# Second attention of a two-block transformer: ScalarE copies the next pair of query rows ahead of the transposed weights

**Trace summary.** One profiled execution on the slowest core, in us unless ns is written; L12 is line 12 of the kernel. 1 busy time (PEld: TensorE's weight loads), 2 busy tenths in 40 slices (PEclk: granted clock), 3 DMA queues, 4 the chain that ended last, 5 costly groups with the idle time before them and its releaser, 6 DMA issues.

```text
span 1523.0 us, 23786 instructions
## 1 busy us (share of the span) xinstructions
PE 1464.4 (96%) x9390; PEld 1211.1 (80%) x9390; DVE 864.5 (57%) x1256; ACT 611.0 (40%) x768; POOL 515.9 (34%) x380
## 2 busy tenths in 40 slices
PE   6999998999999999999999999999999999999999
PEld 5887877898888888889776898888888897777667
DVE  7777777477656660155576676556620273565741
ACT  3555563353232222136555342232221355554541
POOL 3000004205545554532211244545453533422222
PEclk9999999999999999999999999999999999999999
DMA  8412121503232223232202113232323222321111
GB/s 226 123 71 71 70 80 43 212 2 111 84 108 91 102 85 123 96 111 84 83 29 83 56 56 111 83 110 83 110 83 110 97 84 83 116 82 70 70 56 56
DMA packets 22592, 137.24 MB, mean 90 GB/s; under 512 B 2488, under 2 KB 4840, under 8 KB 7280
## 3 DMA queue, kind: packets, MB, share of 16 engines
q1 hardware_dynamic: 17280, 124.79, 23.1%
q10 hardware_dynamic: 5232, 11.32, 3.0%
HBM read 131.89 MB, written 4.21 MB: 89 GB/s over the span
## 4 chain that ended last, share of the span: by engine, by line
issue 41%; PE 38%; POOL 15%; DVE 3%; ACT 1%; DVEq 1%; DMA 0%; ACTq 0%; POOLq 0%; SPq 0%
PE pair L482 12%; PE pair L483 11%; PE pair L484 11%; POOL WL L446 8%; POOL WL L455 6%; PE pair L1070 1%; PE pair L1057 1%; PE pair L989 1%; PE pair L1047 1%; ACT WH L1177 1%; DMA RAW<-stream 0%; DVE PL L2189 0%; DVE SY L1843 0%; DVE SS L1850 0%; DVEq L1874 0%
## 5 line engine op out<-in xcount | busy, mean ns | idle before, releaser
L446 POOL TENSOR_TENSOR WL<-RAW,WH 128x512 fp32r<-128x512 f32 x240 | 327.5, 1397 | 490.8 <-ACT WH L1177 490.8
L482 PE MATMUL pair<-AH,WH 128*128 128x512 f32 (+1 forms) x1240 | 474.2, 382 | 14.6 <-POOL WL L446 11.6
L483 PE MATMUL pair<-AL,WH 128*128 128x512 f32 (+1 forms) x1240 | 463.1, 373 | 0.0
L484 PE MATMUL pair<-AH,WL 128*128 128x512 f32 (+1 forms) x1240 | 463.1, 373 | 0.0
L1177 ACT ACTIVATE WH<-RAW 128x2048 fp32r<-128x2048 f32 x108 | 206.5, 1913 | 468.9 <-PE pair L484 455.3
L455 POOL TENSOR_TENSOR WL<-RAW,WH 128x512 fp32r<-128x512 f32 x136 | 188.2, 1415 | 497.6 <-ACT WH L1177 497.6
L482 PEld LDWEIGHTS pair<-AH,WH 128*128 128x128 f32 x1240 | 233.7, 188 | 63.4 <-POOL WL L446 12.0
L484 PEld LDWEIGHTS pair<-AH,WL 128*128 128x128 f32 x1240 | 233.6, 188 | 42.3
L483 PEld LDWEIGHTS pair<-AL,WH 128*128 128x128 f32 x1240 | 233.8, 189 | 40.5 <-issue 1.9
L1990 DVE TENSOR_SCALAR CA<-pair,PAR 128x512 f32<-128x512 f32 x88 | 67.3, 805 | 146.6 <-PE pair L484 143.7
L482 PE MATMUL pair<-GH,WH 128*128 (+2 forms) x416 | 149.5, 359 | 0.1
(11 more groups left out here) (247 smaller groups left out, 1892.9 us busy)
## 6 DMA issues: line engine op xcount, KB each, us to landing
RAW<-stream SPq DMA_DIRECT2D x115, 1024.0 KB, 4.9
H<-x_t SPq DMA_DIRECT2D x3, 1024.0 KB, 9.1
bias_rows<-ROWS ACTq DMA_DIRECT2D x1, 2048.0 KB, 24.5
BIAS<-bias_rows ACTq DMA_DIRECT2D x1, 2048.0 KB, 7.8
FBC<-forget_rows ACTq DMA_DIRECT2D x4, 512.0 KB, 3.7
out<-H ACTq DMA_DIRECT2D x8, 256.0 KB, 2.0
H<-x_t SPq DMA_DIRECT2D x2, 512.0 KB, 6.8
CON<-consts ACTq DMA_DIRECT2D x1, 513.5 KB, 4.4
```

The costliest lines, as they stand in the source:

```text
L446: pool.tensor_tensor(WL[w][:, part], RAW[raw][:, part], WH[w][:, part].bitcast(F32), ALU.subtract).then_inc(w_lo, 1)
L482: pe.matmul(out_, wh, xh, start=start, stop=False, skip_group_check=shared)
L483: pe.matmul(out_, wh, xl, start=False, stop=False, skip_group_check=shared)
L484: return pe.matmul(out_, wl, xh, start=False, stop=stop, skip_group_check=shared)
```

**Old kernel.**

| | before |
|---|---|
| time, median of 3 | 1528.21 us (1528.11 to 1528.39) |
| the profiled execution's own time | 1524.92 us |
| its span in the profile | 1523.0 us |
| TensorE busy | 1464.4 us, 96% of the span |
| VectorE busy | 864.5 us, 57% |
| ScalarE busy | 611.0 us, 40% |
| GpSimd busy | 515.9 us, 34% |
| the attention that the change touches | about 713 to 826 us of the span |

**Reference program.**

```python
def swa_sink_mixer(h, k, v, w_q, sinks, bias, mask, w_out):
    q = (h @ w_q).reshape(B, nb, SW_WINDOW, SW_KV_HEADS, SW_GROUP, SW_HEAD_DIM)
    ...
    logits = jnp.einsum('bntgrd,bnsgd->bngrts', q, kk).astype(jnp.float32) * scale
    logits = logits + bias...
    logits = jnp.where(mask[None, :, None, None], logits, -jnp.inf)
    m = jnp.maximum(logits.max(-1), sink)
    p = jnp.exp(logits - m[..., None])
    denom = p.sum(-1) + jnp.exp(sink - m)
    o = jnp.einsum('bngrts,bnsgd->bntgrd', p, vv.astype(jnp.float32))
    o = o / jnp.moveaxis(denom, -1, 2)[..., None]
    return o.reshape(B, S, D).astype(h.dtype) @ w_out
```

**Modification.**

`sw_query(c)` no longer splits a weight chunk after its copy. In the loop, ScalarE issues the QB copy of units 1, 5 and 9 ahead of its wait for the transposes and of the PT copy; the split of the next chunk stays behind the PT copy and the sink's copy. The first chunk's copy and split (ahead of the loop) keep their order. No other engine's program changes.

```diff
                 act.wait_ge(w_used, SQ_CHUNK[c] + 1)
                 act.activation(QB[:, 2 * c:2 * c + 2], pair[:, :, :], ACT.Copy).then_inc(qb_copied, 1)
-                split_next(SQ_CHUNK[c])
 
             act.wait_ge(w_used, N_KV + 1)
             act.activation(KT[:, :, :], bank[0][:, :, :], ACT.Copy).then_inc(k_copied, 1)
             sw_query(0)
+            split_next(SQ_CHUNK[0])
...
             for i in range(16):
                 if i + 1 < 16:
                     sw_expo(i + 1)
+                if i in (1, 5, 9):
+                    sw_query((i + 3) // 4)
                 act.wait_ge(p_turned, i + 1)
                 if i >= 2:
                     act.wait_ge(pv_mm, i - 1)
...
                 if i + 3 < 16:
                     sw_sink(i + 3)
                 if i in (1, 5, 9):
-                    sw_query((i + 3) // 4)
+                    split_next(SQ_CHUNK[(i + 3) // 4])
```

**Effect.** About level: a run takes 0.2% less time than it did.

| | before | after |
|---|---|---|
| time, median | 1526.51 us (19 runs, 1524.01 to 1528.92) | 1523.35 us (19 runs, 1521.52 to 1528.52) |
| ratio | | 0.998, 95% interval 0.9974 to 0.9987 |
| the profiled execution's own time | 1524.92 us | 1523.35 us |
| span of the profiled execution | 1523.0 us | 1521.5 us |
| mean granted TensorE clock in it | 0.994 | 0.994 |

The change makes the kernel faster by 3.2 us, 0.2% (0.13 to 0.26%); whether it is more or less than 0.2% the runs do not settle. The median of before was 1528.21 us in the three runs known at first and is 1526.51 us with all 19.

The account below looks back on a forecast made before the run. TensorE was taken to set the pace, with VectorE's chain deciding behind unit 9. Units 1 and 5 at 1.3 to 1.5 us each plus 0.9 us made 3.5 to 3.9 us saved: 1524.6 us, range 1523.8 to 1526.6 us.

Parts of the forecast that it names:

- the copy fits into ScalarE's idle time: Unit 1: the 1.02 us QB copy runs from about 745.0 to 746.0 us during the transposes, where it ended at 747.90.
- The sum of 3.5 to 3.9 us: Total saving: units 1 and 5 give 1.3 to 1.5 us each, unit 9 gives 0.9 us.
- VectorE's loss as the way to the other side: VectorE, overlapping GpSimd longer, loses another 1.4 us at three places; time stays about 1528.5 us (within 0.2%: chance 0.26).
- The time of 1524.6 us: Whole kernel: forecast 1524.6 us, between 1523.8 and 1526.6 us; faster by over 0.2% with a chance of 0.7.
- what follows keeps the saving: Behind the three places: the rest is bound by TensorE and should keep the 3.5 to 3.9 us.

**Why the saving was forecast rightly and the time was not.**

**The main cause.** TensorE waited three times, 1.26 us each by its matmuls, for ScalarE's copy of the next query rows (into QB), because that copy stood behind a wait for transposes that it has nothing to do with. Now ScalarE makes it while it waits for them. The waits are gone (3.8 us of them before, none after), and the stage from unit 1's transposes to unit 15's weighted values takes 78.49 us in place of 82.06: 3.57 us less. Two experiments show that it is the copy's place: put behind the split of the next weight chunk it made the waits 3.06 us each and the kernel 0.62% slower (0.40 to 0.84%), in part because TensorE's clock fell behind these waits; with unit 9 alone in the old order its wait came back, 1.27 us, and the stage took 79.41 us. A third sizes the two halves of the edit: with the copy early and the split held back to about its old place, TensorE had no such wait, but the three places gave 2.3 us in place of 3.5 us, the whole stage 1.37 us (the clock fell there behind a wait of 2.56 us), and the time of 1525.98 us is not told apart from before (1526.72 us). So about a third of the gain comes from the split and the exponentials behind it, which start sooner because the copy no longer stands ahead of them.

**That the copy fits into ScalarE's idle time: right.** It was to start at the transposes and be done ahead of the next scores. It starts 0.20 us behind the transposes' start, and the copy of the transposed weights slips by 0.05 us against them.

**The sum of 3.5 to 3.9 us: right, place by place.** Units 1 and 5 were put at 1.3 to 1.5 us each and gave 1.32 and 1.31; unit 9 was put at 0.9 us and gave 0.89. Why unit 9 gives less is also as forecast: no query pieces are left there, and VectorE's scaling, which ends 0.67 us behind GpSimd's last part before and after, decides when TensorE goes on. GpSimd starts behind the split, and the split came forward by 0.87 us only. With GpSimd's work on these chunks cut to a few columns the scaling took 1.14 us in place of 2.99 to 3.03, and the stage 76.66 us in place of 78.49. The Trainium skill ("SBUF — State Buffer", section "Who interferes with whom") says that `tensor_scalar` can enter a mode of VectorE that needs the port pair shared with GpSimd, and that whichever engine issues first holds the pair for its whole instruction. The traces agree as far as times show it: four scalings that take 1.14 us alone take 3.03 us beside GpSimd.

**VectorE's loss as the way to the other side: right in kind, small in size.** It was feared that each place loses another 1.4 us to GpSimd. The scaling grew from 2.56 to 3.03 us, 0.47 us. In units 1 and 5 that cost nothing, since TensorE had query pieces to multiply meanwhile; in unit 9 it cost 0.44 us, which the sum had in it.

**The time of 1524.6 us: wrong, in its base.** The saving was taken off 1528.21 us, the median of three runs that lay within 0.3 us, and the range went down to 1523.8 us; measured is 1523.35 us. The base is the term that was mis-sized: before took 1526.51 us in 19 runs and 1526.72 us in another 13, and single runs lay between 1523.5 and 1529.0 us. That the three runs lay so close together said little of the spread; why all three lay high is not known, as no clock of theirs is on record. The profiled execution's own time of 1524.92 us, 3.3 us below that median and as far as the whole saving, stood in the same table and was not used; from 1526.51 us the same sum of 3.6 us gives 1522.9 us. The range of 2.8 us, laid around that base, ended 0.45 us above the measured time.

**What makes the base spread.** The mean granted clock of the executions goes with it: of the 13 runs of before, the five at 0.992 took 1528.57 to 1528.97 us, the three at 0.994 took 1526.64 to 1527.04 us and the four at 0.996 took 1523.51 to 1526.47 us. The clock is not all of it: the profiled execution of before, also at 0.994, took 1524.92 us, and the runs of the changed kernel at 0.994 (1521.52 to 1524.10 us) and at 0.996 (1521.89 to 1523.37 us) overlap. At equal clock the change is worth about as much as the stage says: the medians at 0.994 are 1526.72 and 1523.31 us, at 0.996 1525.35 and 1522.49 us, so 3.4 and 2.9 us. Rows of the two profiled executions show where the clock fell in one and not in the other: behind pauses of TensorE of about 3 us. In the one of before it was 0.71 behind a pause of 2.85 us at 1260 us and full behind one of 3.06 us at 1469 us; in the one of after the first had the full clock and the second 0.59. The Trainium skill ("TensorE: Matmul & The Clock Gate", section "HAM oscillation — how this bites in real kernels") tells the same of a matmul loop that waits for data: the array falls to half its clock in the wait and the next burst starts slow. Here the traces agree for the three waits of 3.06 us in the kernel with the late copy, with a fall behind each, and not for the one at 1469 us in before, which had none.

**That what follows keeps the saving: so in the two traces up to the first fall of the clock, open in size in the times.** Between the two profiled executions the changed kernel led by 3.07 us at the end of the stage (about 0.5 us had been lost ahead of it) and by 3.21 us at 1260 us of the span of before; behind that the clock moved the lead by 1.0 us one way and 2.8 us the other. The measured 3.2 us, with an interval from 2.0 to 4.0 us, holds the 3.57 us but does not settle whether all of it arrives.

**What to carry to other kernels.**

A copy that frees another engine belongs ahead of a wait that it doesn't depend on; look for it where one engine's idle time ends in a wait and the other engine's wait names the instruction just behind that. What the same engine does behind the copy counts too: here the early copy without the earlier split and exponentials gave 2.3 of the 3.5 us. Price each place by what decides next there: with other work queued on TensorE the whole wait was won, and at the place without it only what the engine behind (here GpSimd's work, which stretched VectorE's) moved. For a saving of 0.2%, take the base and the range from how far single executions differ, the profiled one among them, and use the length of the stage in the trace as the measure of the mechanism.

**What the runs showed of the hardware that was not expected.**

A pause of TensorE costs more than its length once the clock falls behind it. Waits of 1.26 us and of 1.88 us left the granted clock at 1.00 in these traces; behind waits of 3.06 us in the kernel with the late copy it was 0.57 to 0.64, the 16 small matmuls that followed took up to 2.03 us in place of 1.15, and the stage grew by 9.3 us where the waits and VectorE alone were expected to give 4.1. Behind a wait of 2.56 us, in the kernel with the split held back, it was 0.72 and the next unit took 0.83 us longer. The length of the pause does not decide alone: the same pause of 3.06 us near 1465 us of the span had a fall behind it in one execution and none in another.
